# A hybrid encoder block on 8 cores: the transposes of x, two single v blocks and a divided input transfer, moved into the first pieces

## The chip, the cores and the metric

The kernel runs as one program on the 8 cores of one Trainium2 chip (two dies, cores 0 to 3 and 4 to 7). Each core takes 128 of the 1024 rows of the sequence and streams all weights from HBM for itself; the cores exchange nothing. The metric is the device time in microseconds (us) of the slowest core. The engines of a core are PE (TensorE, matmuls), DVE (VectorE), ACT (ScalarE), POOL (GpSimd) and SP (SyncE), which here only issues DMAs; 16 DMA engines serve a core's queue.

## The reference

Everything is float32, x is 1024 rows by 1024 channels, and one layer is computed:

```
xn   = rmsnorm(x) * norm_mix_g
proj = xn @ w_in                       # 1024 x 2048: columns h, gate b, gate c, v, 512 each
y_conv = b * causal_conv3(c * h)       # depthwise, 3 taps
y_pool = per group of 128 channels, window 2, 4, 8 or 16:
         (trailing mean of v minus v) @ pool_w[group] * pool_scale
x    = x + concat(y_conv, y_pool) @ w_out          # 1024 x 1024
xn   = rmsnorm(x) * norm_mlp_g
x    = x + square(relu(xn @ w_ff1)) @ w_ff2        # 1024 x 4096, 4096 x 1024
out  = rmsnorm(x) * norm_final_g
```

## The kernel before

**Tiles.** A core holds 128 rows of x. Every product has a 128x128 block of activations as the stationary operand and 128 rows by 512 columns of weights, called a block, as the moving one. A `Piece` is 1, 2 or 4 such blocks of one matrix: `k0` is its first block of input channels, `nk` how many. The list PIECES (function `pieces`, line 48) sets the order of everything: the weights lie in HBM in that order, SP loads them in it, and ACT, DVE and PE each walk through it.

**Three engines for each piece.** To keep float32 accuracy the kernel splits each number in two. `split_hi` (ACT, line 405) rounds a landed piece `raw` into `w_hi`; `split_lo` (DVE, line 522) writes `raw - w_hi` to `w_lo`; PE (`products`, line 772) then runs three passes over the piece: hi by hi, and the two mixed ones. For v, h and c each piece also has two halo passes (lines 820 and 823) for the 16 rows ahead of the core's own, so a piece of two blocks is 10 matmuls and a single one 5. The activations are split likewise into `xt_hi` (ACT, line 414, 128x128 each) and `xt_lo` (DVE, line 535).

**The input.** x comes transposed, as 8 column blocks. The first transfer, `head`, carries two of them, the halo, small columns and the first v block; a later one, `x_t_rest`, carries the six others (384 KB). x by rows is made from it on the core: 8 transposes on PE (line 901) into two banks of PSUM, and two copies by DVE (line 591) to `x_rows`. Its square sum (ACT, line 435) gives the norm's factor `rstd`, which is first needed when v is taken out of PSUM (ACT, line 418) for the pooling sums (PE, lines 854 and 857).

**The order at the start.** SP issues head, one v block, h's first piece (2 blocks), x_t_rest, and then the rest of v and h in pieces of 2 blocks; c and b follow in pieces of 4. PE runs 12 warm-up matmuls of ones (line 835; each is two passes in the trace), then pieces 0 and 1 (v, single), 2 (h), 3 to 5 (v, two blocks each, the last is V_END), the transposes of x, 6 to 8 (h), 9 and 10 (c), 11 and 12 (b), then `out`, and for 8 chunks `ff1` and `ff2`.

**What ties the stages.** All queues run in program order, and engines wait for counters. Landed weights lie in a ring of 32 blocks, from which a block is free once DVE has split it; split weights lie in a ring of 20 blocks, from which one is free once PE is done with it. In the last part ACT and DVE also handle the hidden activations (ACT lines 490, 492 and 497, DVE line 662) between two splits.

Of the kernel before, what the change touches and what calls it, by code (L numbers as in the profile page):

```python
# [12 lines left out]
T = SEQ // CORES  # L13
# [9 lines left out]
KB = D // P  # L23
JB = WIDE // P
NH = D // WIDE
PAIR = 2
# [21 lines left out]
def pieces():  # L48

    out = [Piece("v", 0, 0, 0, 1), Piece("v", 0, 0, 1, 1), Piece("h", 0, 0, 0, 2)]  # L50
    out += [Piece(kind, 0, 0, k0, 2) for kind in IN_ORDER[:2] for k0 in range(2, KB, 2)]
    for kind in IN_ORDER[2:]:
# [19 lines left out]
for _n, _p in enumerate(PIECES):  # L72
    LAST[_p.kind, _p.c, _p.n, _p.k0 // 4] = _n
V_END, H_END, C_END, B_END = (LAST[_kind, 0, 0, 1] for _kind in IN_ORDER)
OUT_END = [LAST["out", 0, n, 0] for n in range(NH)]
# [57 lines left out]

WARM_UPS = 12

# [9 lines left out]

REST = (KB - PAIR) * T
SMALL = N_COLS + KB * HALO
FRONT = REST + SMALL + PAIR * T
# [12 lines left out]
def build(nc):  # L161
# [14 lines left out]
    with ExitStack() as ctx:  # L176
# [44 lines left out]

        x_t_rest_landed = sem("x_t_rest_landed")
        rows_transposed, x_ready = sem("rows_transposed"), sem("x_ready")
# [92 lines left out]
        def _(sp):  # L316
# [11 lines left out]
            load(2)  # L328
            sp.dma_start(front_and_raw[:, 0:REST], x_t_rest_in).then_inc(x_t_rest_landed, 16)
            for n in range(3, V_END + 2):  # L330
                load(n)
# [63 lines left out]
        def _(act):  # L395
# [11 lines left out]
            def activations_hi(norm, blocks):  # L407
                gain_at = (COL_GAIN_MIX, COL_GAIN_MLP)[norm]
                for k in blocks:
                    if norm == 0:  # L410
                        act.wait_ge(x_t_rest_landed, 16)
                    elif k % PAIR == 0:
                        act.wait_ge(x_transposed, k // PAIR + 1)
# [11 lines left out]
            split_hi(2)  # L425
            activations_hi(0, range(PAIR, KB))
            split_hi(3)
            split_hi(4)
            split_hi(V_END)

# [86 lines left out]
        def _(dve):  # L517
# [57 lines left out]
            split_lo(2)  # L575
            activations_lo(0, range(PAIR, KB))
            split_lo(3)
            split_lo(4)
            split_lo(V_END)

# [123 lines left out]
        def _(pe):  # L704
# [190 lines left out]
            for n in range(2, len(PIECES)):  # L895
                p = PIECES[n]
                if n == V_END + 1:

                    pe.wait_ge(ident_ready, 1)
                    for k in range(KB):  # L900
                        done = nc.tensor.transpose(psum[BANK_ROWS[k // JB]][:, k % JB * P:(k % JB + 1) * P], x_t(k),  # L901
                                                   ident[:, :])
                        if k % JB == JB - 1:
                            done.then_inc(rows_transposed, 1)
# [96 lines left out]
```

## Time and profile before

| | us |
|---|---|
| median of 3 runs (lowest to highest) | 160.81 (160.54 to 160.89) |
| the profiled execution, its own time | 160.35 |
| its span, slowest core (all cores) | 158.6 (157.9 to 158.6) |
| PE busy, core 5 | 148.8 (94%) |
| DVE busy | 126.7 (80%) |
| ACT busy | 118.0 (74%) |
| mean DMA rate, core 5 | 302 GB/s, 47.94 MB |

The span runs from the first to the last instruction of a core, and the profiled execution took 1.75 us more than it (160.35 - 158.6), which lies around it. Cores 1 and 5 have the longest span; the page shows core 5. Starts in a timeline count from the span's start. The length of a matmul in a row is longer than its share of PE, since matmuls overlap: what one costs is read from start to start, 0.227 us for 512 columns. The "idle before" of an engine names what ended it.

### The profile page before, as it was taken

To read this page: it belongs to the slowest core of one execution; us is meant where nothing else is said; L and a number is where in the kernel's file an instruction comes from. 1 tells how busy PE (TensorE), PEld (TensorE's weight loads), DVE (VectorE), ACT (ScalarE), POOL (GpSimd) and SP (SyncE) were. 2 spreads that over 40 slices of the span, in tenths; PEclk is the share of its full clock that TensorE was granted. 3 is DMA by queue.
4 is the path that set the end of the run, shared out by engine and by line. 5 is a ranking of instruction groups with operands and counts; after the bars stand their busy time and mean duration, and the time that the engine had idled before them with its cause. 6 is when DMAs were issued, how large, how long until landed. Compare 5 with 4: busy or idle time off the path is not lost.

```text
span 158.6 us, 2632 instructions; the slowest of 8 cores (157.9 to 158.6 us)
## 1 busy us (share of the span) xinstructions
PE 148.8 (94%) x712; PEld 123.0 (78%) x712; DVE 126.7 (80%) x151; ACT 118.0 (74%) x152; POOL 10.3 (6%) x25
## 2 busy tenths in 40 slices
PE   6988999999999999999999999999999999999920
PEld 6955888778888888788888888888888888889920
DVE  0647753869898989999995996979988987699952
ACT  3376539599898939598959969599779877879331
POOL 4282004000000000000000000000000000000020
PEclk9999999999999999999999999999999999999985
DMA  4899999999999999999999999999999999995003
GB/s 152 224 306 328 330 318 341 370 324 343 341 339 335 331 347 347 339 331 353 285 316 341 337 341 331 357 341 335 322 366 331 342 337 340 333 297 209 0 0 132
DMA packets 9485, 47.94 MB, mean 302 GB/s; under 512 B 1088, under 2 KB 1344, under 8 KB 5632
## 3 DMA queue, kind: packets, MB, share of 16 engines
q1 hardware_dynamic: 9328, 47.52, 89.7%
q10 hardware_dynamic: 144, 0.26, 0.4%
q8 instruction: 6, 0.10, 0.2%
q14 instruction: 7, 0.06, 0.1%
HBM read 47.25 MB, written 0.52 MB: 301 GB/s over the span
## 4 chain that ended last, share of the span: by engine, by line
PE 87%; DMA 6%; ACT 1%; DVE 1%; SPq 1%; issue 1%; DVEq 0%; ACTq 0%
PE bank L772 71%; DMA raw<-weights 6%; PE bank L787 3%; PE bank L820 3%; PE bank L823 3%; PE bank L829 3%; PE bank L854 1%; PE bank L857 1%; ACT w_hi L405 1%; PE bank L865 1%; PE bank L885 1%; PE bank L901 1%; SPq L324 1%; PE bank L874 0%; ACT mixer L503 0%
## 5 line engine op out<-in xcount | busy, mean ns | idle before, releaser
L522 DVE TENSOR_TENSOR w_lo<-raw,w_hi 128x1024 fp32r<-128x1024 f32 (+2 forms) x78 | 102.8, 1357 | 17.5 <-ACT w_hi L405 16.4
L405 ACT ACTIVATE w_hi<-raw 128x1024 fp32r<-128x1024 f32 (+2 forms) x78 | 87.6, 1161 | 15.1 <-DMA raw<-weights 12.3
L772 PE MATMUL bank<-w_hi,xt_hi 128*128 128x512 f32 x96 | 30.0, 405 | 1.2 <-ACT w_hi L405 1.2
L772 PE MATMUL bank<-w_lo,xt_hi 128*128 128x512 f32 x96 | 29.1, 394 | 0.2 <-DVE w_lo L522 0.2
L772 PE MATMUL bank<-w_hi,xt_lo 128*128 128x512 f32 x96 | 28.6, 391 | 0.0
L772 PEld LDWEIGHTS bank<-w_lo,xt_hi 128*128 128x128 f32 x96 | 17.8, 189 | 5.4 <-issue 1.8
L772 PE MATMUL bank<-w_lo,left_hi 128*128 128x512 f32 x72 | 21.8, 391 | 0.0
L772 PE MATMUL bank<-w_hi,left_hi 128*128 128x512 f32 x72 | 21.7, 392 | 0.0
L772 PE MATMUL bank<-w_hi,left_lo 128*128 128x512 f32 x72 | 21.7, 391 | 0.0
L772 PEld LDWEIGHTS bank<-w_hi,xt_hi 128*128 128x128 f32 x96 | 17.3, 190 | 5.0 <-issue 2.0
L772 PEld LDWEIGHTS bank<-w_hi,xt_lo 128*128 128x128 f32 x96 | 18.0, 188 | 4.0
L772 PEld LDWEIGHTS bank<-w_hi,left_lo 128*128 128x128 f32 x72 | 13.4, 188 | 2.8
L772 PEld LDWEIGHTS bank<-w_lo,left_hi 128*128 128x128 f32 x72 | 13.4, 188 | 2.8
L772 PEld LDWEIGHTS bank<-w_hi,left_hi 128*128 128x128 f32 x72 | 13.3, 188 | 2.6
L391 POOL TENSOR_TENSOR mixer<-x_rows,mixer 128x512 f32<-128x512 f32 x1 | 1.3, 1294 | 122.6 <-DVE x_rows L667 122.6
L490 ACT ACTIVATE mixer<-bank 128x512 f32<-128x512 f32 x8 | 4.7, 591 | 5.2 <-PE bank L772 5.2
L820 PE MATMUL bank<-w_hi,halo_t 128*128 128x512 f32 x24 | 7.3, 392 | 0.0
L823 PE MATMUL bank<-w_lo,halo_t 128*128 128x512 f32 x24 | 7.3, 390 | 0.0
L835 PE MATMUL bank<-ones 128*128 128x128 f32 x24 | 5.5, 427 | 1.5 <-DVE ones L567 1.5
L835 PEld LDWEIGHTS bank<-ones 128*128 128x128 f32 x24 | 5.2, 331 | 1.4 <-issue 1.4
L662 DVE TENSOR_TENSOR left_lo<-bank,left_hi 128x512 fp32r<-128x512 f32 x8 | 5.5, 685 | 0.4 <-ACT left_hi L497 0.4
L492 ACT ACTIVATE hid<-mixer 128x512 f32<-128x512 f32 x8 | 5.1, 634 | 0.7
(100 smaller groups left out, 103.4 us busy)
## 6 DMA issues: line engine op xcount, KB each, us to landing
raw<-weights SPq DMA_DIRECT2D x30, 1024.0 KB, 19.0
raw<-weights SPq DMA_DIRECT2D x26, 512.0 KB, 16.1
raw<-weights SPq DMA_DIRECT2D x3, 256.0 KB, 13.5
raw<-head SPq DMA_DIRECT2D x1, 480.0 KB, 3.2
raw<-x_t_rest SPq DMA_DIRECT2D x1, 384.0 KB, 7.5
pool_map_head_sb<-pool_map_head SPq DMA_DIRECT2D x1, 288.0 KB, 16.9
out<-mixer SPq DMA_DIRECT2D x2, 128.0 KB, 2.2
out<-mixer ACTq DMA_DIRECT2D x1, 256.0 KB, 2.3
```

The source lines that it names most:

```text
L324: sp.dma_start(raw[:, in_raw(group.start, group.stop)], source(group)).then_inc(raw_landed[t % LANDINGS], 16)
L405: nc.scalar.activation(w_hi[:, in_split(n)], raw[:, in_raw(n, n + 1)], ACT.Copy).then_inc(w_hi_ready, 1)
L490: nc.scalar.activation(relu[c % 2], psum[BANK_FF1[c % 2]][:, :], ACT.Relu).then_inc(relu_ready, 1)
L492: nc.scalar.activation(hid[:, c % 2, :], relu[c % 2], ACT.Square).then_inc(hid_ready, 1)
L522: nc.vector.tensor_tensor(w_lo[:, in_split(n)], raw[:, in_raw(n, n + 1)], w_hi[:, in_split(n)].bitcast(F32), ALU.subtract).then_inc(w_lo_r ...
L662: nc.vector.tensor_tensor(hid_lo[:, c % 2, :, :], by_block(psum[BANK_HID[c % 2]][:, :]), hid_hi[:, c % 2, :, :].bitcast(F32), ALU.subtract ...
L772: done = nc.tensor.matmul(target(p), stationary, moving, start=first and i == 0, stop=last and i == 3 * p.nk - 1)
L787: done = nc.tensor.matmul(psum[BANK_LAST[q]][:, 0:QUARTER], block_of(p, kk)[activations == "lo"], (w_lo if weights == "lo" else w_hi)[:, a ...
L820: nc.tensor.matmul(psum[BANK_HALO[p.kind]][:, :], halo_t[:, p.k0 + kk, :], w_hi[:, split_block(n, kk)], start=first and kk == 0, stop=False)
L823: done = nc.tensor.matmul(psum[BANK_HALO[p.kind]][:, :], halo_t[:, p.k0 + kk, :], w_lo[:, split_block(n, kk)], start=False, stop=last and ...
L829: last = nc.tensor.transpose(psum[bank][:, j * T:(j + 1) * T], src[:, j * P:(j + 1) * P], ident[:, :])
L835: nc.tensor.matmul(psum[BANK_WARM][:, 0:P], ones[:, :], ones[:, :], start=True, stop=True)
```

## The change

Four things change; nothing else is touched.

1. v's blocks 2 and 3, one piece of two blocks before, are two pieces of one block, each with its own transfer and splits; the order of kinds and blocks is the same as before.
2. `x_t_rest` is issued in two DMAs: blocks 2 and 3 of x behind h's first piece (128 KB), blocks 4 to 7 (256 KB) behind the two single v pieces. Each has its own counter. ACT and DVE split the first two between h's first piece and the single v pieces, and the other four behind these.
3. PE transposes x behind the single v pieces (after piece V_HALF, which is 4) and ahead of v's last two pieces; it was behind all of v. It now waits for both parts of x_t_rest itself.
4. WARM_UPS is 10, it was 12.

```diff
-    out = [Piece("v", 0, 0, 0, 1), Piece("v", 0, 0, 1, 1), Piece("h", 0, 0, 0, 2)]
-    out += [Piece(kind, 0, 0, k0, 2) for kind in IN_ORDER[:2] for k0 in range(2, KB, 2)]
+    out = [Piece("v", 0, 0, 0, 1), Piece("v", 0, 0, 1, 1), Piece("h", 0, 0, 0, 2), Piece("v", 0, 0, 2, 1), Piece("v", 0, 0, 3, 1)]
+    out += [Piece("v", 0, 0, k0, 2) for k0 in range(JB, KB, 2)]
+    out += [Piece("h", 0, 0, k0, 2) for k0 in range(2, KB, 2)]
...
+V_HALF = LAST["v", 0, 0, 0]
...
-WARM_UPS = 12
+WARM_UPS = 10
...
+REST_PARTS = [range(PAIR, JB), range(JB, KB)]
...
-            sp.dma_start(front_and_raw[:, 0:REST], x_t_rest_in).then_inc(x_t_rest_landed, 16)
-            for n in range(3, V_END + 2):
+
+            def load_x_t_rest(i):
+                at = slice((REST_PARTS[i].start - PAIR) * T, (REST_PARTS[i].stop - PAIR) * T)
+                sp.dma_start(front_and_raw[:, at], x_t_rest_in[:, at]).then_inc(x_t_rest_landed[i], 16)
+
+            load_x_t_rest(0)
+            load(3)
+            load(4)
+            load_x_t_rest(1)
+            for n in range(V_HALF + 1, V_END + 2):
                 load(n)
...
-                        act.wait_ge(x_t_rest_landed, 16)
+                        act.wait_ge(x_t_rest_landed[k >= JB], 16)
...
-            activations_hi(0, range(PAIR, KB))
+            activations_hi(0, REST_PARTS[0])
             split_hi(3)
             split_hi(4)
+            activations_hi(0, REST_PARTS[1])
+            split_hi(5)
             split_hi(V_END)
...
-            activations_lo(0, range(PAIR, KB))
+            activations_lo(0, REST_PARTS[0])
             split_lo(3)
             split_lo(4)
+            activations_lo(0, REST_PARTS[1])
+            split_lo(5)
             split_lo(V_END)
...
-                if n == V_END + 1:
+                if n == V_HALF + 1:
 
                     pe.wait_ge(ident_ready, 1)
+                    for landed in x_t_rest_landed:
+                        pe.wait_ge(landed, 16)
                     for k in range(KB):
```

The instructions on PE from the last v piece on, before (bank3 collects v, bank4 its halo, bank1 and bank2 take x by rows, bank5 collects h):

```order
L772 MATMUL bank3<-w_hi,xt_hi 128x512 x2
L772 MATMUL bank3<-w_hi,xt_lo 128x512 x2
L772 MATMUL bank3<-w_lo,xt_hi 128x512 x2
L820 MATMUL bank4<-w_hi,halo_t 128x512 x2
L823 MATMUL bank4<-w_lo,halo_t 128x512 x2
L901 MATMUL bank1<-ident,raw 128x128 x4
L901 MATMUL bank2<-ident,raw 128x128 x4
L772 MATMUL bank5<-w_hi,xt_hi 128x512 x2
```

PE behind h's first piece, in the changed kernel (its lines 787, 835, 838 and 918 are 772, 820, 823 and 901 of before):

```order
L787 MATMUL bank3<-w_hi,xt_hi 128x512
L787 MATMUL bank3<-w_hi,xt_lo 128x512
L787 MATMUL bank3<-w_lo,xt_hi 128x512
L835 MATMUL bank4<-w_hi,halo_t 128x512
L838 MATMUL bank4<-w_lo,halo_t 128x512
L787 MATMUL bank3<-w_hi,xt_hi 128x512
L787 MATMUL bank3<-w_hi,xt_lo 128x512
L787 MATMUL bank3<-w_lo,xt_hi 128x512
L835 MATMUL bank4<-w_hi,halo_t 128x512
L838 MATMUL bank4<-w_lo,halo_t 128x512
L918 MATMUL bank1<-ident,raw 128x128 x4
L918 MATMUL bank2<-ident,raw 128x128 x4
```

The two single v pieces stand as two groups of five, and the eight transposes follow them, where they stood behind v's last piece.

ACT from the first splits on, before:

```order
L405 ACTIVATE w_hi<-raw 128x512 x2
L424 ACTIVATE halo_t<-halo_scaled_t 128x8x16
L405 ACTIVATE w_hi<-raw 128x1024
L414 ACTIVATE xt_hi<-raw 128x128 x6
L405 ACTIVATE w_hi<-raw 128x1024 x5
L435 ACTIVATE mixer,sumsq<-x_rows 128x1024
```

And in the changed kernel (lines 416, 425, 435 and 448 are 405, 414, 424 and 435 of before):

```order
L416 ACTIVATE w_hi<-raw 128x512 x2
L435 ACTIVATE halo_t<-halo_scaled_t 128x8x16
L416 ACTIVATE w_hi<-raw 128x1024
L425 ACTIVATE xt_hi<-raw 128x128 x2
L416 ACTIVATE w_hi<-raw 128x512 x2
L425 ACTIVATE xt_hi<-raw 128x128 x4
L416 ACTIVATE w_hi<-raw 128x1024 x4
L448 ACTIVATE mixer,sumsq<-x_rows 128x1024
```

Two of the six splits of x stay behind h's first piece, four follow the single v pieces.

SP's queue, before:

```order
L326 DMA raw<-head 128x960
L324 DMA raw<-weights 128x512
L324 DMA raw<-weights 128x1024
L329 DMA raw<-x_t_rest 128x768
L324 DMA raw<-weights 128x1024 x4
L334 DMA halo_rows<-x_halo 16x1024 x2
```

And in the changed kernel (lines 329, 327, 335 and 345 are 326, 324, 329 and 334):

```order
L329 DMA raw<-head 128x960
L327 DMA raw<-weights 128x512
L327 DMA raw<-weights 128x1024
L335 DMA raw<-x_t_rest 128x256
L327 DMA raw<-weights 128x512 x2
L335 DMA raw<-x_t_rest 128x512
L327 DMA raw<-weights 128x1024 x3
L345 DMA halo_rows<-x_halo 16x1024 x2
```

The single v transfers now stand between the two parts of x_t_rest.

## Rows read from the trace of the kernel before

**Rows 1.** Page: first line, DMA row of section 2, chain by engine

```profile
span 158.6 us, 2632 instructions; the slowest of 8 cores (157.9 to 158.6 us)
...
DMA  4899999999999999999999999999999999995003
...
PE 87%; DMA 6%; ACT 1%; DVE 1%; SPq 1%; issue 1%; DVEq 0%; ACTq 0%
```

**Rows 2.** Waits, PE, core 5: who waited for whom, total us, times, longest

```profile
PE bank L772 <- ACT w_hi L405: 1.2, 2, 0.6
PE bank L772 <- DVE w_lo L522: 0.2, 1, 0.2
```

**Rows 3.** Timeline, PE, core 5: start us, us long, operation, count, idle before

```profile
12.29 0.62 PE L823 MATMUL bank<-w_lo,halo_t 128*128 128x512 f32 x2
13.52 0.70 PE L772 MATMUL bank<-w_hi,xt_hi 128*128 128x512 f32 x2 [0.60 <-ACT w_hi L405]
...
16.17 0.62 PE L772 MATMUL bank<-w_hi,xt_hi 128*128 128x512 f32 x2
...
20.71 1.03 PE L901 MATMUL bank<-ident,raw 128*128 128x128 f32 x8
21.50 0.71 PE L772 MATMUL bank<-w_hi,xt_hi 128*128 128x512 f32 x2
```

**Rows 4.** Timeline of ACT, core 5, first 30 us

```profile
8.76 1.06 ACT L405 ACTIVATE w_hi<-raw 128x1024 fp32r<-128x1024 f32 x1 [1.58 <-DMA raw<-weights]
9.97 1.87 ACT L414 ACTIVATE xt_hi<-raw 128x128 fp32r<-128x128 f32 x6 [0.16 <-DMA raw<-x_t_rest]
12.18 1.06 ACT L405 ACTIVATE w_hi<-raw 128x1024 fp32r<-128x1024 f32 x1 [0.34 <-DMA raw<-weights]
13.88 1.06 ACT L405 ACTIVATE w_hi<-raw 128x1024 fp32r<-128x1024 f32 x1 [0.65 <-DMA raw<-weights]
...
22.80 1.06 ACT L435 ACTIVATE mixer<-x_rows 128x1024 f32<-128x1024 f32 x1 [2.65 <-DVE x_rows L591]
...
25.84 1.90 ACT L405 ACTIVATE w_hi<-raw 128x2048 fp32r<-128x2048 f32 x1
...
28.44 1.92 ACT L405 ACTIVATE w_hi<-raw 128x2048 fp32r<-128x2048 f32 x1 [0.61 <-DMA raw<-weights]
```

**Rows 5.** Timeline of DVE, core 5, first 30 us

```profile
21.41 1.29 DVE L591 COPY x_rows<-bank 128x512 f32<-128x512 f32 x2 [1.84 <-PE bank L901]
...
27.85 2.29 DVE L522 TENSOR_TENSOR w_lo<-raw,w_hi 128x2048 fp32r<-128x2048 f32 x1 [1.41 <-ACT w_hi L405]
```

**Rows 6.** Timeline of PE, core 5, third pass of the first c piece

```profile
30.29 1.16 PE L772 MATMUL bank<-w_lo,xt_hi 128*128 128x512 f32 x4
```

**Rows 7.** Timeline of PE on core 0 and on core 2: the warm-ups

```profile
1.47 4.26 PE L835 MATMUL bank<-ones 128*128 128x128 f32 x24 [1.47 <-DVE ones L567]
...
1.47 5.43 PE L835 MATMUL bank<-ones 128*128 128x128 f32 x24 [1.47 <-DVE ones L567]
```

**Rows 8.** Timeline of ACT, core 5, near the end

```profile
135.19 1.06 ACT L405 ACTIVATE w_hi<-raw 128x1024 fp32r<-128x1024 f32 x1 [0.80 <-DMA raw<-weights]
...
137.37 1.04 ACT L405 ACTIVATE w_hi<-raw 128x1024 fp32r<-128x1024 f32 x1
```

**Rows 9.** Timeline of DVE, core 5, near the end

```profile
138.58 1.23 DVE L522 TENSOR_TENSOR w_lo<-raw,w_hi 128x1024 fp32r<-128x1024 f32 x1 [0.93 <-ACT w_hi L405]
```

**Rows 10.** Timeline of PE, core 5, near the end

```profile
140.32 0.61 PE L772 MATMUL bank<-w_lo,left_hi 128*128 128x512 f32 x2
```

**Rows 11.** Timeline of PE, core 1: before and behind its first full v piece

```profile
12.99 0.62 PE L823 MATMUL bank<-w_lo,halo_t 128*128 128x512 f32 x2
...
16.34 0.62 PE L772 MATMUL bank<-w_hi,xt_hi 128*128 128x512 f32 x2
```

**Rows 12.** Timeline of DVE and then of PE, core 1, near the end

```profile
143.97 5.52 DVE L522 TENSOR_TENSOR w_lo<-raw,w_hi 128x1024 fp32r<-128x1024 f32 x5 [0.46 <-ACT w_hi L405]
...
147.00 0.62 PE L772 MATMUL bank<-w_lo,left_hi 128*128 128x512 f32 x2
```

More of the change, by code:

```diff
@@ L220, in build @@
         psum = [ctx.enter_context(nc.psum_tensor(f"bank{b}", [P, WIDE], F32)) for b in range(8)]
-        x_t_rest_landed = sem("x_t_rest_landed")
+        x_t_rest_landed = [sem(f"x_t_rest_landed{i}") for i in range(len(REST_PARTS))]
         rows_transposed, x_ready = sem("rows_transposed"), sem("x_ready")
```

## The prediction

> **What bounds the kernel now.** I read the page first. Its chain is 87% PE, and the DMA engines are full in every slice from the third to the 36th of 40 [rows 1]. So there are two streams: PE, which is on the path, and the weights out of HBM, which never pause either and are done some 10 us before PE. Then the waits of PE: it waited 1.2 us in two pieces for `w_hi` and 0.2 us for `w_lo` [rows 2], and for nothing after the first 14 us. The timeline says where [rows 3]: the last halo pass of h's first piece starts at 12.29; two matmuls of 512 columns take 0.454 from start to start (ten of them 2.27: 16.17 to 20.71 are two v pieces, 4.54), so PE is free at 12.75. The first two-block v piece starts at 13.52 and the one behind it at 16.17, 2.65 later instead of 2.27. Between h's first piece and the second full v piece PE thus loses 16.17 - 12.75 - 2.27 = 1.15 us. Its cause is arrival: ACT had split h's first piece, waited for x_t_rest (384 KB), split six blocks of x in 1.87 us, and waited for the 512 KB of v, which had landed at 12.18 [rows 4].
>
> Last I asked what else would be late if PE were early. From landing on, weights go through ACT and DVE whether PE waits or not. Near the end on core 5 a split on ACT starts when its transfer lands, at 135.19; two operations on the hidden activations follow, then the next split at 137.37 [rows 8], whose `w_lo` DVE makes from 138.58 to 139.81 [rows 9]. PE uses it at 140.32 [rows 10]: it has 0.51 us in hand. On core 1, with the same span, the nearest place is later: DVE starts a row of splits at 143.97 behind ACT, the second ends at 143.97 + 2 x 1.23 = 146.43, and PE uses it at 147.00 [rows 12]: 0.57 in hand.
>
> **The change part by part.**
>
> *Arrival, at the start.* From the landing of h's first piece (8.76) to that of v's (12.18), 384 + 512 KB came in 3.42 us, 262 KB per us [rows 4]. The same 896 KB now come as 128, 256, 256 and 256 KB. By bytes alone they land at 9.25 (x's blocks 2 and 3), 10.2 and 11.2 (single v pieces) and 12.2 (x's last four). The transfer behind them lands as before, 13.88.
>
> *ACT and DVE there.* ACT is done with h's piece at 9.8. Two x splits at 0.31 (1.87 / 6) end at 10.4. A single v piece costs at most the 1.06 of a double one, so they end by 11.5 and 12.5, and the four x splits by 13.7: before 13.88, so ACT's next split doesn't move. DVE needs 1.23 for two blocks [rows 9] and about half for one; the second single piece has its `w_lo` by 13.3.
>
> *PE there.* Piece by piece: the first single piece starts at 12.75 (w_hi by 11.5) and ends at 13.9, the second (w_hi by 12.5, w_lo wanted at 14.3) at 15.0. The transposes want x's last blocks (12.2) and take 21.50 - 20.71 = 0.79 [rows 3], until 15.8. The third v transfer wants w_hi, 13.88 + 1.06 = 14.9, and w_lo, about 16.3, in its third pass at 16.7. Nothing waits. PE reaches h's second piece at 12.75 + 3 x 2.27 + 0.79 = 20.35, with 0.1 for restarts 20.45, against 21.50 [rows 3]: 1.05 us earlier. The bounds: nothing is won if the small transfers land over a microsecond late, and no more than 1.15 can be. On core 1 h's piece came later: free at 12.99 + 0.45 = 13.44, next full piece at 16.34 less 2.27 = 14.07, a loss of 0.63 [rows 11]. I take 1.05 for core 5 and 0.6 for core 1.
>
> *The transposes.* They cost 0.79 in either place. What moves is what waits for them: DVE stood idle 1.84 us before it copied x, and ACT 2.65 before the square sum [rows 4, 5]. Both end. That covers the next thing that would be late: `w_lo` of the first c piece is made from 27.85 to 30.14 [rows 5] for a pass that starts at 30.29 [rows 6], just in time. PE now wants it at 29.2. ACT's split for it started at 25.84 only because of the square sums; it may start up to 1.84 earlier, if the piece has landed. It has: the c piece behind it was waited for at 28.44 [rows 4], and those 1024 KB and 352 KB of constants ahead of them take 4.6 us at the 301 KB per us of 12.18 to 13.88, so the first c piece lands by about 23.9. The start at 24.1 gives `w_lo` at 28.4, 0.8 in hand. Without the moved transposes this cover is gone and some 0.9 of the 1.05 with it.
>
> *Warm-ups.* The 24 passes took 4.26 us on core 0 and 5.43 on core 2 [rows 7]: equal work in less time, so by their length the clock went from 1.2 to 2.4 GHz well within them on core 0 and about at their end on core 2. Four passes less free PE 0.45 to 0.9 us earlier, for the first v block. That wins nothing, since h's first piece starts by its landing and split, 8.76 + 1.06 = 9.82. It costs nothing if the clock still rises before 9.9; bound from above: if it rises only behind h's first piece, ten matmuls take double, 2.27 more. I take nothing, as core 0 ran products right behind short warm-ups.
>
> The Trainium skill, "TensorE: Matmul & The Clock Gate", Part 1, says that the warm-up is a budget of time and not a number of matmuls, and that its end varies from run to run. The spread from 4.26 to 5.43 for the same 24 passes agrees. By that rule ten serve as twelve do, as the first v block follows them at once; by a count, the slow case below would hold.
>
> *The stream of weights.* The same bytes, two more transfers, SP far ahead. The price of a transfer's own start is not in the trace apart. From below it is nothing: x_t_rest's 384 KB landed 1.21 us behind h's piece, 317 KB per us, no slower than the next. From above: the first v transfer took 2.21 (9.97 to 12.18) where the one behind it took 1.70 [rows 4]; if that 0.51 is what a transfer costs, two cost 1.0. I take 0.05, nearest to the first.
>
> *The sum.* The front gives 1.05 on core 5 and 0.6 on core 1, and the end lets through 0.51 and 0.57, less 0.05. Nothing else on the path changes, and PE's wait for `w_lo` at 140 takes the rest. Core 5: 158.6 - 0.46; core 1: 158.6 - 0.52; so the span is near 158.15, 0.45 less. The profiled execution (160.35, of which 1.75 outside the span) would take 159.9. The median of the runs is 0.46 above it; 160.81 - 0.45 = 160.36, and I say 160.35, in its own range 160.0 to 160.65.
>
> **The rivals.**
>
> *The front passes whole.* If the last transfers of an execution land a little earlier, all of 1.05 arrives on most cores: 159.8. For it: 0.5 in hand on every core would be enough with 0.5 us of luck. Against it: the slowest of eight counts, and core 1 has only 0.6 to give.
>
> *The end takes all.* The transfers near the end land 0.5 us later, by small transfers or by chance, and the path is DMA, ACT, DVE from 135 on: 160.8. For it: the median run was 0.46 slower than the profiled one, and if late landings made it so, nothing was in hand in it. Against it: the profiled one shows no such wait at all.
>
> *Transfers cost their start.* The place is the queue between 9 and 13 us. Each of the two added transfers holds the stream up by 0.51, all later ones land 1.0 later, and what is beyond the 0.51 in hand at 140 is time lost: +0.5, 161.3. It decides from 0.51 of delay on, and measures as slower from 0.83. For it: the 2.21 against 1.70. Against it: x_t_rest itself shows none.
>
> The Trainium skill, "DMA: Bandwidth & Descriptors", section "Bandwidth", speaks against the change: batch transfers to 1 MiB or more. Its figures for 64 KB and 1 MB (0.95 and 6.15 us), put on a line, are an estimate of 1.2 us more for the four small transfers than for the two; by them the time would be 161.5. The row of x_t_rest disagrees.
>
> *The clock rises late.* Ten matmuls at half speed, 2.27 - 1.05 = 1.2 more: 162.0.
>
> **How the numbers follow.** Forecast 53%, front whole 11%, end takes all 22%, transfers' start 10%, clock 4%. A measurement of this kernel can tell about 0.2% (0.32 us) from no change. Four fifths of the forecast's range and the whole-front case are faster by more: 0.43 + 0.11 = 0.54. The rest of the forecast and the end-takes-all case are the same: 0.32. The last two are slower: 0.14. The range reaches down past the whole-front case, 159.7, and up to most of the way into the transfers' start, 161.15, which leaves out some 15 in 100.
>
> **What would show it.** Right, step by step: PE starts the first single v piece within 0.1 of the end of h's first piece; transposes near 15; h's second piece near 20.45 on core 5; DVE's idle before the copies gone; no wait at the first c piece; warm-ups 20 passes and h's first piece still near 9.9; a new wait of 0.2 to 0.6 of PE for `w_lo` between 139 and 148 on the slowest cores. Wrong: PE more than 0.5 later than 20.45; waits between 25 and 60; no new wait near the end (then the gain is about 1); or ACT's late splits, which end their DMA waits near 135 to 147, more than 0.3 later than before.

## The result: slower by 0.64%, and the profile after

The kernel before ran in 160.84 us, the changed one in 161.93 us (medians of eight runs each). The ratio is 1.0064 [1.0042, 1.0086]. The forecast was 160.35 with a range up to 161.15: wrong in its sign, and outside the range. On another chip the unchanged changed kernel came to 1.0049 [1.0014, 1.0084] (run e5 below), so it is no matter of one chip. One of the changed kernel's eight executions took 174.89 us, with two cores at a granted clock of 0.86; executions disturbed like it, of any kernel, are left out of the ratios, means and counts of this document.

The page of the changed kernel, its first line, two rows of slices and its chain (for the same lines of before see [rows 1]):

```profile
span 160.1 us, 2635 instructions; the slowest of 8 cores (157.6 to 160.1 us)
...
PE   6979999999989999999999999999999999979930
...
DMA  4999999999999999999999999999999999993003
...
PE 58%; DMA 19%; issue 6%; ACT 5%; SPq 5%; DVE 4%; DVEq 0%; ACTq 0%
```

Three things are to be seen. The chain was 87% PE and is now 58% PE and 19% DMA: the core that ended last was held by transfers. The DMA row looks as it did, and it hides what has changed, as will be seen. And the first line gives a spread of 2.5 us between cores, where before all eight lay between 157.9 and 158.6. The spans core by core:

```profile
core 0: 157.7 us, clock 0.985
core 1: 157.8 us, clock 0.985
core 2: 158.5 us, clock 0.995
core 3: 160.1 us, clock 0.990
core 4: 160.1 us, clock 0.993
core 5: 157.6 us, clock 0.990
core 6: 157.7 us, clock 0.990
core 7: 158.0 us, clock 0.994
```

Against the same core before, five of the eight are 0.5 to 1.0 us faster, one is as it was, two are 1.5 to 2.2 us slower; the slowest core is the time. So there are two questions: did the front give what it should, and what holds cores 3 and 4?

**The front.** Timeline of PE of the changed kernel, core 0 (start us, us long, line, operation, count, idle before):

```profile
10.10 0.70 PE L787 MATMUL bank<-w_hi,xt_hi 128*128 128x512 f32 x2
...
12.89 0.40 PE L787 MATMUL bank<-w_hi,xt_hi 128*128 128x512 f32 x1
...
15.18 1.03 PE L918 MATMUL bank<-ident,raw 128*128 128x128 f32 x8
15.97 0.70 PE L787 MATMUL bank<-w_hi,xt_hi 128*128 128x512 f32 x2
...
20.63 0.61 PE L787 MATMUL bank<-w_hi,xt_hi 128*128 128x512 f32 x2
```

12.89 is the first single v piece, right behind h's first piece; 15.18 the transposes; 15.97 the third v transfer; 20.63 h's second piece. Nothing waits among them. On the core that ended last, core 3, the same places are 13.46, 15.73, 16.52 and 21.18, as gapless: its h piece came later, at 10.63 (core 0: 10.10).

**The middle.** Behind 24 us PE of the kernel before waits on no core until 60 us. In the changed kernel it waits once on each of four cores. These are the waits of the two slowest, core 3 and then core 4, and between them ACT of core 3 where the lateness comes from:

```profile
44.67 0.63 PE L844 MATMUL bank<-ident,mixer 128*128 128x128 f32 x4 [0.40 <-DVE mixer L619]
...
36.07 1.92 ACT L416 ACTIVATE w_hi<-raw 128x2048 fp32r<-128x2048 f32 x1 [1.36 <-DMA raw<-weights]
...
43.79 0.63 PE L844 MATMUL bank<-ident,mixer 128*128 128x128 f32 x4 [0.66 <-DVE mixer L619]
```

The transfer that ACT waited for on core 3 landed at 35.9, on the same core before at 34.0; on core 4 at 35.0 and 34.0. DVE's splits follow ACT's, and DVE writes `mixer` behind them, so PE waits for it.

**The end.** ACT's splits near the end, first of core 0 and then of core 3 (the bracket is the idle time before and what ended it; compare [rows 8]):

```profile
144.47 1.06 ACT L416 ACTIVATE w_hi<-raw 128x1024 fp32r<-128x1024 f32 x1 [0.64 <-DMA raw<-weights]
145.70 2.10 ACT L416 ACTIVATE w_hi<-raw 128x1024 fp32r<-128x1024 f32 x3 [0.16 <-DMA raw<-weights]
...
141.87 1.06 ACT L416 ACTIVATE w_hi<-raw 128x1024 fp32r<-128x1024 f32 x1 [0.32 <-DMA raw<-weights]
143.93 0.60 ACT L510 ACTIVATE left_hi<-bank 128x512 fp32r<-128x512 f32 x1 [1.00 <-PE bank L844]
144.42 3.04 ACT L416 ACTIVATE w_hi<-raw 128x1024 fp32r<-128x1024 f32 x3
147.64 2.10 ACT L416 ACTIVATE w_hi<-raw 128x1024 fp32r<-128x1024 f32 x3 [0.18 <-DMA raw<-weights]
```

The last group of splits starts by its landing, at 145.70 on core 0 and at 147.64 on core 3. On PE of core 3 the lateness shows as waits that before did not have:

```profile
140.75 0.70 PE L787 MATMUL bank<-w_hi,left_hi 128*128 128x512 f32 x2 [0.40 <-ACT left_hi L510]
142.03 0.70 PE L787 MATMUL bank<-w_lo,left_hi 128*128 128x512 f32 x2 [0.59 <-DVE w_lo L535]
```

**Landings, engine by engine.** A transfer is spread over 16 DMA engines, and the trace has a landing for each. For every core of each profiled execution, the table below goes by the time of the last landing of weights, the median of the 16 landings of the last transfer, and the lag: by how much the last of the 16 came behind the last but one, as a mean over the weight transfers behind the 25th. Worked out from the trace's landings:

```
                         last landing     median     lag of the      slowest
                         mean    latest   engine     worst core      span
before                   147.39  147.52   145.49     1.0             158.6
changed                  147.50  149.25   145.53     2.2             160.1
changed, again (e5)      147.63  149.83   145.58     2.1             160.3
```

The median engine is where it was, to 0.1 us. What has moved is the last of the 16 landings, on two of eight cores: on core 3 of the changed kernel, at a transfer late in the stream, the 16 landings lie at 118.4 (first), 119.8 (median), 121.5 (last but one) and 124.5 (last); on core 0 at 118.7, 120.1, 121.7 and 121.7. A transfer counts as landed with its last engine. The trace doesn't name the engine of a landing; that it is one and the same that stays behind is inferred from the lag, which on core 3 is 2.4 to 3.7 us at every transfer from 120 to 145 us (up to 2 us before that, 1.2 at the last four). Over the eight cores of the changed kernel the last landing and the span go together with a correlation of 0.98 (before: -0.30); the span ends 10.5 to 11.4 us behind that landing. The Trainium skill, "DMA: Bandwidth & Descriptors", section "Why a DMA increments its semaphore by 16 and not by 1", says that the engines of a DMA "finish independently, and the semaphore counts them"; the landings of core 3 agree, with 3.0 us between the fifteenth and the sixteenth.

And here is how the gain of the front is lost on the way, as PE's start against the same core before (us, negative is earlier):

```
            h's second   first c   ff1       ff2       ff2
            piece        piece     chunk 0   chunk 6   chunk 7
core 0      -0.81        -0.91     -0.52     -0.55     -0.55
core 1      -0.82        -0.93     -1.16     -1.12     -0.93
core 3      +0.05        -0.04     +0.66     +1.25     +2.31
core 4      -1.30        -1.40     -0.66     +0.40     +1.53
core 5      -0.14        -0.23     -0.63     -0.63     -0.62
```

Core 4 had the largest gain of these, 1.4 us, and lost 2.9 between 30 us and the end; core 3 lost 2.3. About 0.7 of each went at the wait near 44 us, most of the rest at two waits from 140 on. Cores 1 and 5 keep what they had or more; core 0 lost 0.4 at its wait near 30 us, which is read further below.

### The profile page after: what moved, and what is told of

It is laid out like the page before. It is cut to its first block, busy times and chain, and to the rows that moved or that the text cites. A ratio compares the mean times of both kernels' runs of the same rounds, so it can differ in the third digit from the quotient of the medians.

```text
span 160.1 us, 2635 instructions; the slowest of 8 cores (157.6 to 160.1 us)
## 1 busy us (share of the span) xinstructions
PE 149.4 (93%) x708; PEld 121.9 (76%) x708; DVE 128.1 (80%) x152; ACT 118.4 (74%) x153; POOL 10.1 (6%) x25
## 4 chain that ended last, share of the span: by engine, by line
PE 58%; DMA 19%; issue 6%; ACT 5%; SPq 5%; DVE 4%; DVEq 0%; ACTq 0%
PE bank L787 49%; DMA raw<-weights 19%; PE bank L802 3%; SPq L327 3%; PE bank L844 2%; DVE w_lo L535 2%; ACT w_hi L416 2%; ACT mixer L452 1%; PE bank L869 1%; PE bank L872 1%; SPq L345 1%; PE bank L835 1%; PE bank L838 1%; PE bank L880 1%; ACT left_hi L473 1%
## 5 line engine op out<-in xcount | busy, mean ns | idle before, releaser
L535 DVE TENSOR_TENSOR w_lo<-raw,w_hi 128x1024 fp32r<-128x1024 f32 (+2 forms) x79 | 104.6, 1354 | 19.7 <-ACT w_hi L416 16.2
L416 ACT ACTIVATE w_hi<-raw 128x1024 fp32r<-128x1024 f32 (+2 forms) x79 | 88.6, 1150 | 22.4 <-DMA raw<-weights 18.2
L850 PE MATMUL bank<-ones 128*128 128x128 f32 x20 | 4.6, 428 | 1.5 <-DVE ones L580 1.5
L850 PEld LDWEIGHTS bank<-ones 128*128 128x128 f32 x20 | 4.3, 331 | 1.4 <-issue 1.4
```

What stands on the lines that cost most here:

```text
L416: nc.scalar.activation(w_hi[:, in_split(n)], raw[:, in_raw(n, n + 1)], ACT.Copy).then_inc(w_hi_ready, 1)
L535: nc.vector.tensor_tensor(w_lo[:, in_split(n)], raw[:, in_raw(n, n + 1)], w_hi[:, in_split(n)].bitcast(F32), ALU.subtract).then_inc(w_lo_r ...
L850: nc.tensor.matmul(psum[BANK_WARM][:, 0:P], ones[:, :], ones[:, :], start=True, stop=True)
```

## The experiments

All ratios are to the kernel before on the same chip, with the 95% interval. The theories that the expectations speak of are these: that one edit of the transfers does the harm (x_t_rest in two parts, or more and smaller transfers); that an early PE does it, by when it frees buffers or by what it then runs beside; and that late landings of some cores take whatever the front gives. The diffs are against the kernel named.

**e1: only the transposes moved**, before the last v piece but one, all transfers as before.

```diff
-                if n == V_END + 1:
+                if n == V_END - 1:
                     pe.wait_ge(ident_ready, 1)
+                    pe.wait_ge(x_t_rest_landed, 16)
```

> The kernel before with the transposes of x alone moved: ahead of the second of its two-block v pieces instead of behind the last. Transfers, splits and the 12 warm-ups are those of before. Theory S (the divided transfers at the start make single DMA engines late, by 2 us on one or two cores, and that costs the time): no divided transfer, so no late engine; PE still starts its first full v piece near 13.5 us, so 160.6 to 160.9, within 0.2% of before, last landing of every core 146.8 to 147.6. Theory H (PE being early uses up the reserve before the end, and ordinary late landings then count): PE is not early here either, so also the same. Theory T (the moved transposes themselves disturb later stages, such as the wait of PE for DVE's z near 44 us): slower by 0.5 us or more.

Measured: 0.9990 [0.9966, 1.0013]. No difference that can be told.

**e2: only the order and the transfers**, the transposes back where they stood and twelve warm-ups (against the changed kernel).

```diff
-WARM_UPS = 10
+WARM_UPS = 12
...
-                if n == V_HALF + 1:
+                if n == V_END + 1:
```

> The changed kernel with the transposes of x put back behind all of v, and 12 warm-ups again: the two single v pieces and the divided x_t_rest are what is left of the change. Theory S (divided transfers make single DMA engines late): slower than before like the changed kernel, 161.5 to 162.3, with a last landing of 148 us or more on at least one core of the profiled execution while the median of its 16 engines is unchanged. Theory T (the moved transposes do the harm): as before or up to 0.5 us faster, 160.3 to 160.8. Theory H (PE being early exposes late landings that were always there): PE is about 0.8 to 1.0 us early at the start here too, so 160.4 to 161, never slower than before by more than chance, and the last landings are as before.

Measured: 1.0012 [0.9990, 1.0034]. Its profiled execution shows the same picture: worst lag 2.1, latest landing 149.5. Neither half alone shows the harm surely, and the two together do.

**e3: PE early by itself.** The kernel before, with the halo products of one two-block v piece left out, which makes PE 0.91 us earlier without touching a transfer.

```diff
+                elif n == V_END - 1:
+                    products(n).then_inc(piece_done, 1)
```

> The kernel before, with the four halo matmuls of its second two-block v piece left out (0.91 us of PE work; the halo sum of v then lacks two input blocks). All transfers are those of before; only PE is 0.9 us earlier from 16 us on, as in the changed kernel. Theory H (PE early makes buffers free earlier and changes the stream or exposes it): slower or no faster than before, with last landings of 148 us and more on some cores, as in the changed kernel. Theory S (divided transfers do it): stream as before, last landings 146.8 to 147.6, and the gain that the prediction reckoned with, 0.4 to 0.6 us, limited by the 0.5 us in hand near 140: 160.2 to 160.5.

Measured: 0.9977 [0.9951, 1.0003], or -0.37 us for 0.91 us less work of PE. An early PE does no harm with before's transfers. By its middle value it is worth less than half of what it saves; the interval goes from nothing to 0.8 us.

**e4: the changed kernel with PE late**, five more warm-up calls ahead of the single v pieces.

```diff
+                if n == 3:
+                    warm_up(5)
```

> The changed kernel with five more matmuls of ones (1.1 us) between h's first piece and the first single v piece, so that PE is as late as in the kernel before while transfers, splits and order are those of the changed kernel. Theory S (divided transfers make single DMA engines late by about 2 us): the late engines are still there, last landings of 148 to 149 us on one or two cores, and they exceed the 0.5 us in hand: 161.5 to 162.5, as slow as the changed kernel or slightly slower. Theory H (PE being early is what disturbs the stream): back to 160.6 to 161.0, last landings 146.8 to 147.6 everywhere.

Measured: 1.0062 [1.0037, 1.0088]. Delaying PE gives nothing back that can be seen, but the run is not a clean one: the time outside the slowest span is 2.50 us on average, 1.74 to 1.84 in every other kernel. Of the 1.1 us between the medians, 0.75 lies there and is no matter of this question; the slowest span itself is 0.4 longer than before's (160.31 against 159.89, means of the runs). Why ten more small passes lengthen what lies outside the span stays open.

**e5 and e6: the changed kernel again, with ten and with twelve warm-ups.**

```diff
-WARM_UPS = 10
+WARM_UPS = 12
```

> The changed kernel itself, on the chip and beside the runs of before that the three kernels after it share, so that they can be set against it. Theory S (divided transfers let one of the 16 DMA engines of a core fall 2 to 3 us behind, and the late landings stand in place of the gain): ratio 1.002 to 1.008 to before, with one to three cores of the profiled execution whose last engine is 2 us or more behind the last but one from 90 us on. Theory C (chance of the chip on which it was first timed): ratio 0.996 to 1.001, no such core.

> The changed kernel with 12 warm-up matmuls again. Theory S (transfers): same as the changed kernel within 0.2%, 1.002 to 1.008 to before. Theory W (two warm-ups less leave PE idle 0.7 us before its first product and let the clock rise later or fall, which costs time later): at least 0.3% faster than the changed kernel, near 1.000 or below.

Measured: 1.0049 [1.0014, 1.0084] and 1.0031 [1.0002, 1.0061]. The loss repeats, and the warm-ups aren't what it hangs on; whether they have a share can't be told from the two.

**e7: x_t_rest in one transfer**, ahead of the two single v blocks, all else as in the changed kernel.

```diff
-            load_x_t_rest(0)
+            sp.dma_start(front_and_raw[:, 0:REST], x_t_rest_in).then_inc(x_t_rest_landed[0], 16)
             load(3)
             load(4)
-            load_x_t_rest(1)
```

> The changed kernel with x_t_rest in one DMA again, ahead of the two single v transfers. Theory S, if the divided input with its 1 and 2 KB rows taken out of rows of 3 KB is what sets an engine back: back to 0.997 to 0.999 of before, no core with an engine 2 us behind. Theory S, if the number of transfers is (the two single v pieces stay): still 1.001 or more. PE starts the first single v piece up to 0.3 us later than in the changed kernel, which its waiting near the end hides.

Measured: 1.0001 [0.9967, 1.0035]: the loss seemed gone, which pointed at the division of x_t_rest. The f runs below were made to test that.

**e8: the order of PE's work as changed, the transfers exactly as before.**

```diff
-    out = [range(n, n + 1) for n in range(B_END + 1)]
+    out = [range(n, n + 1) for n in range(3)] + [range(3, 5)] + [range(n, n + 1) for n in range(5, B_END + 1)]
...
-            activations_hi(0, REST_PARTS[0])
+            activations_hi(0, range(PAIR, KB))
             split_hi(3)
             split_hi(4)
-            activations_hi(0, REST_PARTS[1])
```

> The changed kernel with exactly the transfers of before (x_t_rest whole; v's blocks 2 and 3 in one transfer, still split and multiplied as two single pieces; all six x splits ahead of them): the moved transposes, the single pieces on ACT, DVE and PE and the 10 warm-ups are left of the change. Theory S (divided transfers cost): PE is 0.5 to 0.9 us early and the stream is undisturbed, so 0.996 to 0.999 of before and the fastest of the four kernels. Theory O (order or warm-ups cost, not the transfers): as slow as the changed kernel, 1.002 or more.

Measured: 1.0025 [0.9981, 1.0070]: unclear between no change and the full loss. In its profiled execution the worst lag is 1.8 and the correlation of landing and span 0.83.

**f1: only the division of x_t_rest**, in the kernel before.

```diff
-            sp.dma_start(front_and_raw[:, 0:REST], x_t_rest_in).then_inc(x_t_rest_landed, 16)
+            for i, at in enumerate((slice(0, PAIR * T), slice(PAIR * T, REST))):
+                sp.dma_start(front_and_raw[:, at], x_t_rest_in[:, at]).then_inc(x_t_rest_landed[i], 16)
```

> The kernel before with one edit: x_t_rest in two DMAs (128 and 256 KB, rows of 1 and 2 KB out of rows of 3 KB), issued one behind the other in the old place. Pieces, transposes and warm-ups are those of before. So far the five profiled kernels with a divided x_t_rest had a core whose slowest DMA engine was 2.0 to 2.9 us behind the last but one on average over the later transfers, and the five with it whole had at most 1.8. Theory D (dividing x_t_rest alone does that): 1.002 to 1.006 of before, at least one core with 2.0 or more, last landing of the slowest core 148.8 us or later. Theory N (the number and the order of transfers in the first pieces together do it, the two single v transfers among them): within 0.1% of before. Theory C (chance): the same, and no pattern in the kernels beside it.

Measured: 1.0013 [0.9989, 1.0036].

**f2: the two parts of x_t_rest as two arrays of their own**, so that each is read in one row a partition (against the changed kernel).

```diff
-    x_t_rest_in = dram("x_t_rest", [P, REST])
+    x_t_parts_in = [dram("x_t_a", [P, PAIR * T]), dram("x_t_b", [P, JB * T])]
```

> The changed kernel, but the two parts of the transposed input lie in HBM as two arrays of their own, so that each of the two DMAs reads one contiguous array (rows of 1 and 2 KB end to end) where it read pieces out of rows of 3 KB. Sizes, order and everything else as in the changed kernel. Theory D1 (the stride in HBM sets engines back): back to 0.997 to 1.000 of before. Theory D2 (the small rows or the added transfer do, wherever they are read from): like the changed kernel, 1.002 to 1.006, with a core whose slowest engine is 2 us behind.

Measured: 1.0039 [1.0017, 1.0061]. The layout in memory isn't it.

**f3: e7 with twelve warm-ups.**

> The changed kernel with x_t_rest whole again and 12 warm-ups: single v pieces with transfers of their own and the moved transposes are left. With 10 warm-ups this was 1.0001 of before (0.9967 to 1.0035). Theory D (only the division costs) and PE being early (0.9977 when PE was made 0.9 us earlier by left-out work): 0.996 to 0.999. Theory N (the single v transfers cost too): 0.999 to 1.003. If warm-ups matter, it is below the 1.0001 with 10 of them by 0.1 to 0.2%.

Measured: 1.0039 [1.0007, 1.0071]. With x_t_rest whole there is a loss again. Together with f1, where the division alone shows none, this speaks against the theory that the division does it. The intervals of e7 and f3 overlap, so e7's 1.0001 can be the low end of a scatter.

**f4: the two single v blocks in one transfer**, x_t_rest divided.

```diff
             load_x_t_rest(0)
             load(3)
-            load(4)
             load_x_t_rest(1)
```

> The changed kernel with v's blocks 2 and 3 in one transfer between the two parts of x_t_rest (still split and multiplied as two single pieces). Against the kernel with exactly the transfers of before this adds only the division of x_t_rest. Theory D (the division costs): 1.002 to 1.006, a core with its slowest engine 2 us behind. Theory N (the number of transfers costs, in proportion): about half of the changed kernel's loss, 1.001 to 1.003, no core as far behind as that.

Measured: 1.0032 [1.0003, 1.0062]. Nor do the small v transfers do it by themselves.

So every kernel with the changed order lies between 1.0001 and 1.0064, whichever transfer is mended, and every kernel with before's order of pieces (e1, e3, f1) between 0.9977 and 1.0013. The two groups touch, at e7 and e2. What was left was the theory that the front's gain meets a stream with no slack. That one can be tested by giving the stream slack.

**h1 and h2: a shorter stream.** In the kernel before (h1) and in the changed one (h2), of one 1 MB transfer in mid-stream (second half of ff1's chunk 1, near 60 us) only the first 256 KB are loaded; every operation on every engine stays, on old weights, so the output is not the reference's. The median landing of the last transfer comes 2 us earlier by it (143.6 in h1, 145.5 in before).

```diff
+                if PIECES[group.start][:4] == ("ff1", 1, 0, 4):
+                    at = in_raw(group.start, group.stop).start
+                    sp.dma_start(raw[:, at:at + WIDE], source(group)[:, 0:WIDE]).then_inc(raw_landed[t % LANDINGS], 16)
+                    return
```

> The kernel before with one 1 MB weight transfer in the middle (landing near 60 us) cut to its first 256 KB; the engines split and multiply old weights in its place, the same work. Later landings come about 2.3 us earlier. Theory L (late landings near the end cost time): little or nothing to lose there in the kernel before, 0.996 to 1.000. Theory E (something on the engines costs, not the landings): 1.000.

> The changed kernel with the same transfer cut to 256 KB, same work on all engines. Theory L (the front gives 0.5 to 1 us on most cores, and late landings near the end take it and more): 0.992 to 0.996 of before and 0.3 to 0.6% below the other shortened kernel beside it, with no wait of PE for weights behind 60 us. Theory E (the change costs time on the engines): 1.000 or more, and no faster than the other shortened kernel.

Measured, beside each other on one chip: 1.0010 [0.9975, 1.0045] for h1 and 0.9969 [0.9943, 0.9995] for h2. The same slack is worth nothing that can be told to the kernel before, and with it the changed kernel, which loses 0.5% on the chip of e5, gains 0.3%. The changed kernel without the slack was not run on this chip. The mean span of all eight cores says it more plainly, because the slowest of eight hides much (means over the runs, us):

```
                    mean of cores   slowest core   slowest - mean
before (with e5)    158.54          159.13         0.59
changed (e5)        158.72          159.87         1.15
before (with h)     158.57          159.18         0.61
h1                  158.40          159.24         0.84
h2                  157.94          158.76         0.82
```

With slack in the stream the changed kernel's average core is 0.63 us faster than before, 0.46 beyond h1 (standard error 0.08). For the slowest core the same difference is 0.48 with a standard error of 0.30, so it is not clear there. Without it the average core is 0.18 slower, and the slowest lies 1.15 above the average instead of 0.59. Not every kernel of the changed order looks so: in f2 the average core is 0.59 later than in before, and the slowest lies 0.83 above it (0.75 in before beside it); in e2 the average is 0.24 later and the distance 0.90 (0.88).

ACT's timeline near the end on core 0 of h2 shows the waits for landings gone; its six last splits run in a row, where the changed kernel had the two rows that end in "DMA" above:

```profile
141.38 0.60 ACT L514 ACTIVATE left_hi<-bank 128x512 fp32r<-128x512 f32 x1 [1.30 <-PE bank L848]
141.87 5.19 ACT L420 ACTIVATE w_hi<-raw 128x1024 fp32r<-128x1024 f32 x6
```

A late landing is still there in h2 (worst lag 2.3), but in its profiled execution PE of no core loses more than 0.4 us to before's from 60 us on, where cores 3 and 4 of the changed kernel lost 1.6 and 2.2 there. The expectation had put the gain at more than was measured; the front's full 0.6 to 1.05 doesn't arrive in the slowest core even so. The slack comes near 60 us and helps nothing ahead of it: core 2 of h2 lost 1.7 between 30 and 50 us, at PE's waits near 33, 45 and 50, and core 6 lost 1.0 at the wait for `w_lo` near 30. Another part is seen in the next section, under the warm-ups.

Four more runs, g1 to g4 (before unchanged, first tries of h1 and h2, and e8 with twelve warm-ups), were made on a chip on which before itself took 173 us at a granted clock near 0.9, and say nothing on this.

No version was clearly faster than the kernel before: e3 leaves work out, h2 loads less.

## Why the prediction was wrong, step by step

*The front: right on six of eight cores.* PE starts the first single v piece with no gap, the transposes stand at 14.9 to 15.9, and h's second piece is 0.6 to 1.3 earlier than before on six cores. Core 3 gains nothing (21.18): its first h piece started only at 10.63. On core 5, for which 20.45 was forecast, it is at 21.36, only 0.14 earlier; the cause is the clock:

```profile
1.47 4.61 PE L850 MATMUL bank<-ones 128*128 128x128 f32 x20 [1.47 <-DVE ones L580]
6.96 0.77 PE L787 MATMUL bank<-w_hi,xt_hi 128*128 128x512 f32 x1 [0.89 <-DVE xt_hi L583]
...
9.92 0.63 PE L835 MATMUL bank<-w_hi,halo_t 128*128 128x512 f32 x1
10.35 0.63 PE L838 MATMUL bank<-w_lo,halo_t 128*128 128x512 f32 x1
10.77 0.53 PE L835 MATMUL bank<-w_hi,halo_t 128*128 128x512 f32 x1
11.14 0.39 PE L838 MATMUL bank<-w_lo,halo_t 128*128 128x512 f32 x1
11.37 0.61 PE L787 MATMUL bank<-w_hi,xt_hi 128*128 128x512 f32 x2
```

Matmuls of 512 columns start 0.43 apart until 10.77 and 0.23 apart from 11.14 on, and h's first piece began at 11.37 and not at 9.9. The trace has no record of this core's clock ahead of 11.1 us; on core 0 of e4 the spacing was the same 0.43 where the granted clock is 0.50, which is 1.2 GHz.

*The warm-ups: "nothing" was wrong, in a minor way.* The twenty passes took 4.61 on this core, 0.23 each, as slow as the 24 in 5.43 on core 2 before [rows 7], so by their length the clock had not risen in them; and they now end before x's first blocks are split, with PE idle for 0.89 in between. On core 0 of e4 twenty took 4.03, so it had risen; behind an idle gap of 1.69 us it fell again, and products started 0.43 apart from 8.69 to 10.82 (granted clock 0.50 from 9 to 11 us). Over all runs told here the mean granted clock of a core was below 0.983 in 35 of 544 cases with ten warm-ups and in 13 of 1336 with twelve. This is a rough measure: it has the three cores of e4's profiled execution on which the clock fell again (0.977 to 0.979), but not core 5 above (0.990). Such a core seldom sets the time: in 7 of 68 runs it was the slowest, 3 of them in h2's eight (once level with another core). Whether it is the passes that are missing or the gap behind them, no run tells. It was forecast as a rival (clock late, 162.0) with all cores at once in mind; here it came on one core, and in e4 on three.

*The cover by the moved transposes, "no wait at the first c piece": missed.* The forecast had `w_lo` of the first c piece done at 28.4 with 0.8 in hand. The split on ACT did start early, but DVE and POOL met. Timelines of the changed kernel's core 0 (DVE, POOL), then of core 3 of e5 (DVE, POOL):

```profile
26.25 3.34 DVE L535 TENSOR_TENSOR w_lo<-raw,w_hi 128x2048 fp32r<-128x2048 f32 x1 [1.87 <-ACT w_hi L416]
26.15 1.28 POOL L397 TENSOR_TENSOR bands_sb<-bands_sb,ident 128x512 f32<-128x512 f32 x1 [0.20 <-POOL bands_sb L393]
```

```profile
26.40 2.29 DVE L535 TENSOR_TENSOR w_lo<-raw,w_hi 128x2048 fp32r<-128x2048 f32 x1 [1.54 <-ACT w_hi L416]
26.54 3.29 POOL L397 TENSOR_TENSOR bands_sb<-bands_sb,ident 128x512 f32<-128x512 f32 x1 [0.20 <-POOL bands_sb L393]
```

Alone they take 2.29 [rows 5] and 1.29 (core 5 before). Whichever starts second is longer by about the time that the other still has: 3.34 where POOL was 0.10 ahead, 3.29 on POOL where DVE was. So on core 0 `w_lo` was ready at 29.6 and PE waited 0.33 at its third pass. On the other cores of this execution it was just in time; in e5 PE waited there on four cores, 0.15 to 0.45, and in h2 up to 0.93. The Trainium skill, "SBUF — State Buffer", section "SBUF: two separate sides", says of the port pair that VectorE and GpSimd share that it is an exclusive lock, held for the whole instruction, also for a VectorE operation with two SBUF inputs beside a GpSimd one that reads SBUF; the two pairs of rows agree.

*"Nothing else on the path changes": wrong.* Waits between 25 and 60 us were a sign of being wrong, and they came: besides those for `w_lo`, 0.40 and 0.66 near 44 us on cores 3 and 4 and 0.29 near 49 on core 6; in e5 six of eight cores waited somewhere in this stretch. Behind the first c piece no reserve had been read in this stretch.

*The stream of weights: the step that failed.* It was costed at 0.05 with bounds of 0 and 1.0, and the end was reckoned with 0.51 and 0.57 in hand, as if landings near the end stayed as they were. For the median DMA engine that held: 145.53 against 145.49. But a transfer lands with its slowest engine, and that was 1.7 us later on the worst core (149.25 against 147.52). PE's new wait for `w_lo` near the end did come on cores 3 and 4, 0.59 as the signs had it, but with another of 0.35 to 0.40 ahead of it; the two cost some 1.6 us from start to start on each. On core 5, whose 0.51 went into the sum, none came. The reserve was read on two cores of one execution; what was needed is the reserve of the worst core of eight, over executions, and on core 4 not even a gain of 1.4 at the front covered the lateness. The prediction also misread how close the two streams end: it has the weights done "some 10 us before PE", but that is the distance to the end of the span. On core 5 before the last weights land at 147.5 and PE's last matmuls start at 151.07. The median run was 0.46 above the profiled one already before the change; the prediction had noted this, under the rival "end takes all", and it was the hint to take. That rival had the right mechanism, the landings near the end, at 22%, but stopped at 160.8.

*"Transfers cost their start" (161.3): right sign, wrong cause.* The small transfers land in time, and with one of them or both mended (e7, f3, f4, e8) a loss is still seen in f3 and f4; e7 and e8 can't be told from either.

*What stays open.* That late landings on some cores take the gain is shown for the profiled execution by its timelines, and for the average core by h1 and h2. Whether the changed order makes landings late, and why, is not shown. No single edit does it: not the division of x_t_rest (f1, f3), nor its layout (f2), nor the single v transfers (f4), nor the warm-ups alone (e6), nor an early PE alone (e3). The worst lag of the profiled executions doesn't part the orders cleanly either. With the changed order of pieces it is 2.2, 2.1 (e5), 2.1 (e2), 2.8 (e4), 2.0 (e6), 1.5 (e7), 1.8 (e8), 1.2 (f2), 1.9 (f3), 1.5 (f4) and 2.3 (h2); with before's it is 1.0, 0.6 (e1), 1.4 (e3), 1.2 (f1) and 1.9 (h1). f2 is slower by 0.39% at a lag of 1.2. In e1, with before's transfers, landings of up to 148.6 go with the spans too (correlation 0.92). One profiled execution of each kernel is thin ground for a lag that differs from run to run, and the kernels of the changed order can't be told from each other by their ratios.

## What to carry to other kernels

Where a kernel on eight cores streams from HBM without a pause, a reserve near the end is to be read as the worst core's over several executions, from the landing of the slowest of the 16 DMA engines; what one typical core has in hand says little on the slowest. Time saved at the front was worth here only what that stream let through, and a cheap test comes before the work: move the front by leaving out a little work, once with the stream as it is and once with one transfer shortened, ahead of the places where something waits. When work moves earlier, look at what the other engines run beside it, POOL too, since the second of two operations that met there took up to 2 us longer, though neither is long.

## What the runs showed of the hardware beyond this

The last of a core's 16 landings came 2.4 to 3.7 us behind the other fifteen, at every transfer from 120 to 145 us, on core 3 and not on core 0, with the same work on both; the mean rate (299 GB/s on core 3, 304 on core 0) hardly shows it. On three cores of e4, PE's clock rose during twenty warm-up passes and fell back to a granted 0.50 at 8.1 to 9.4 us, 1 to 2.3 us after the first products, which an idle gap of 0.8 to 1.7 us preceded. And an element-wise operation of DVE and one of POOL were each seen to take 1.0 to 2.0 us more when started beside the other.
